# Storing the rows of each streamed unit so that 16 transfer engines read one 64 KB stretch together

### What does this kernel compute?

```python
h = rms_norm(x, pre_norm_w)
z = h @ w_in                      # 2048 columns in, all branches' projections out
# A: y_ret = silu(rg) * group_norm(retention(rq, rk, rv))       8 heads of 128
# B: y_dsa = silu(ag) * top-128 attention(aq, ak, av, indexer)  8 heads of 128
# C: y_mem = silu(mg) * attention(mq, rms_norm(mem) @ w_mem_kv) 4 heads of 256
merged = (sigmoid(g_ret) * (y_ret @ w_up_ret) + sigmoid(g_dsa) * (y_dsa @ w_up_dsa)
          + sigmoid(g_mem) * (y_mem @ w_up_mem))
out = x + rms_norm(merged @ w_o, post_norm_w)
```

### Which lines change?

Inside a unit, row `8e + i` of before (e from 0 to 15, i from 0 to 7) is stored as row `16i + e`, and the transfer's source is read in the order e, i, so that each row lands in the same partition as before. The first index of the source pattern now has 16 entries, each of 8 rows that lie 64 KB apart; before, each group of 8 rows was 32 KB of consecutive memory. Nothing else differs.

```diff
@@ unit(u), on SyncE
-                sp.dma_start(raw_place(u), stream[u]).then_inc(raw_in[slot], 16)
+                sp.dma_start(raw_place(u), stream[u].rearrange("(i e) n -> e i n", e=16)).then_inc(raw_in[slot], 16)
@@ lay_out(inputs), on the host
-        stream[u] = part.reshape(P, UNIT)
+        stream[u] = part.reshape(16, 8, UNIT).transpose(1, 0, 2).reshape(P, UNIT)
```

### What did one profiled run look like?

One profiled execution on the slowest core, in us unless ns is written; L12 is line 12 of the kernel. 1 busy time (PEld: TensorE's weight loads), 2 busy tenths in 40 slices (PEclk: granted clock), 3 DMA queues, 4 the chain that ended last, 5 costly groups with the idle time before them and its releaser, 6 DMA issues.

```text
span 710.2 us, 9252 instructions; the slowest of 8 cores (704.7 to 710.2 us)
## 1 busy us (share of the span) xinstructions
PE 632.2 (89%) x3898; PEld 370.9 (52%) x3898; DVE 163.1 (23%) x302; ACT 131.0 (18%) x198; POOL 61.8 (9%) x46
## 2 busy tenths in 40 slices
PE   4468989999999999996999999999999999875673
PEld 0024555556666666663666666667777465510110
DVE  1221312112342324677200006011322200010102
ACT  0221212210112222120321211134122121100000
POOL 1022412210000001000000000024011000000000
PEclk9899999999999999996999999999999999997998
DMA  8999999999988999993899999999999999999992
GB/s 263 341 329 330 337 327 333 335 331 334 323 265 258 303 319 317 301 333 142 251 306 311 325 323 292 309 333 335 323 338 332 328 336 320 341 334 309 337 330 72
DMA packets 60552, 218.47 MB, mean 308 GB/s; under 512 B 6880, under 2 KB 7136, under 8 KB 60384
## 3 DMA queue, kind: packets, MB, share of 16 engines
q1 hardware_dynamic: 60512, 217.89, 94.4%
HBM read 217.34 MB, written 0.52 MB: 307 GB/s over the span
## 4 chain that ended last, share of the span: by engine, by line
PE 57%; DMA 23%; issue 10%; DVE 4%; POOL 3%; SPq 1%; ACT 1%; DVEq 0%; ACTq 0%; POOLq 0%
PE ps L792 21%; DMA raw<-stream 21%; PE ps L815 9%; PE ps L908 4%; PE ps L887 4%; PE ps L843 3%; PE ps L888 3%; PE ps L889 3%; DMA x_rows<-own_rows 3%; PE ps L844 2%; PE ps L845 2%; POOL sqs L574 2%; POOL xl L560 1%; PE ps L965 1%; SPq L519 1%
## 5 line engine op out<-in xcount | busy, mean ns | idle before, releaser
L792 PE MATMUL ps<-raw,own 128*64 128x512 f32 x832 | 220.0, 626 | 31.2 <-DMA raw<-stream 31.1
L815 PEld LDWEIGHTS ps<-q,raw 128*128 128x128 f32 x768 | 90.5, 192 | 18.0 <-DMA raw<-stream 8.8
L792 PEld LDWEIGHTS ps<-raw,own 128*64 128x64 f32 x832 | 47.1, 138 | 93.9 <-DMA raw<-stream 54.6
L815 PE MATMUL ps<-q,raw 128*128 128x64 f32 x768 | 93.2, 274 | 2.0 <-DMA raw<-stream 1.3
L560 POOL TENSOR_TENSOR xl<-raw,xh 128x224 fp32r<-128x224 f32 x24 | 31.9, 1330 | 483.8 <-ACT xh L620 483.8
L686 ACT ACTIVATE ut<-ps,nw 128x512 f32<-128x512 f32 (+1 forms) x48 | 29.6, 616 | 159.2 <-PE ps L889 159.2
L1175 DVE SCALAR_TENSOR_TENSOR tr<-ps,nw,tr 128x512 fp32r<-128x512 f32 (+1 forms) x48 | 31.7, 660 | 118.6 <-ACT tr L668 118.4
L843 PE MATMUL ps<-xh,tr 128*128 128x256 f32 (+3 forms) x160 | 55.3, 346 | 0.0
L668 ACT ACTIVATE tr<-ps,nw 128x512 fp32r<-128x512 f32 (+1 forms) x48 | 29.5, 614 | 137.3 <-PE ps L815 137.3
L887 PE MATMUL ps<-pt_hi,xh 128*128 128x256 f32 (+3 forms) x160 | 54.6, 341 | 0.0
L908 PEld LDWEIGHTS ps<-raw,ut 128*64 128x64 f32 x768 | 43.4, 137 | 20.0 <-issue 16.7
(11 more groups left out here) (166 smaller groups left out, 429.6 us busy)
## 6 DMA issues: line engine op xcount, KB each, us to landing
raw<-stream SPq DMA_DIRECT2D x408, 512.0 KB, 11.6
x_rows<-own_rows SPq DMA_DIRECT2D x1, 1024.0 KB, 19.2
ik_raw<-ikw SPq DMA_DIRECT2D x1, 640.0 KB, 20.3
x_t<-own_t SPq DMA_DIRECT2D x1, 512.0 KB, 3.8
x_again<-own_rows SPq DMA_DIRECT2D x2, 256.0 KB, 15.5
post_b<-post_w SPq DMA_DIRECT2D x2, 256.0 KB, 17.2
out<-o_rows SPq DMA_DIRECT2D x4, 128.0 KB, 2.4
cst<-consts SPq DMA_DIRECT2D x1, 66.0 KB, 3.6
```

Of the source, the lines that this page charges most:

```text
L792: ins = mm(ps[T * par:T * par + T, p % 2, :], rows[:, k, :], w[:, GC * par:GC * par + GC], start=k == 0, stop=k == units_of(name) - 1)
L815: ins = mm(dst, w[:, P * n:P * n + P], q, start=first, stop=last)
```

### How long did it take before?

| what | value |
|---|---|
| time, median of 3 runs | 715.18 us (713.69 to 716.98) |
| the profiled execution: its own time | 712.44 us |
| the profiled execution: span of the slowest core | 710.2 us |
| spans of the 8 cores | 704.7 to 710.2 us |
| TensorE busy | 632.2 us, 89% of the span |
| queue q1, share of 16 transfer engines | 94.4% |
| moved | 218.47 MB, mean 308 GB/s |
| one unit, from issue to landing, median | 11.6 us |

### What happened to the run time?

Slower: a run takes 20.3% more time than it did.

| what | before | after |
|---|---|---|
| time, median | 716.08 us (4 runs, 713.69 to 728.63) | 860.64 us (4 runs, 856.74 to 878.22) |
| ratio of times | | 1.203 (95% interval 1.200 to 1.206) |
| the profiled execution: its own time | 712.44 us | 862.30 us |
| the profiled execution: span of the slowest core | 710.2 us | 860.1 us |
| spans of the 8 cores | 704.7 to 710.2 us | 796.5 to 860.1 us |

The ratio leaves out the slowest execution of each kernel (728.63 and 878.22 us), which lay over 1.5% above the fastest one.

The account below looks back on a forecast made before the run. The prediction took the kernel as bound in turn by full transfer engines (18 to 100 us, after 600 us) and TensorE (200 to 300, 400 to 600 us). 715.2 - 1.5 = 713.7 us, range 701 to 722 us.

Parts of the forecast that it names:

- The stream binds from 18 to 100 us and after 600 us, TensorE in between.: TensorE waits 58.3 us for the stream at L792: 17.2 us from 18 to 100 us, 25.2 us after 600 us.
- The change moves no work ... Only the source addresses that the 16 engines read at one moment lie closer together.: Stream loads: still 408 units of 512 KB, 4 KB rows into the same partitions, same waits; only source addresses differ.
- A doubled issue cost for three dimensions stays hidden.: Queue's issue of a unit: 0.33 us, even doubled, hides behind the 1.6 us a unit takes at 333 GB/s.
- Either the engines or the memory set the rate; if the memory does, neighbouring rows may be read quicker.: Full stretches: engines setting the rate, no change; memory, 2% higher rate saves about 4 us; weighed, 1.5 us taken off.
- The strongest way to slower: engines meeting on one part of memory, a rate 4% lower, 735 us.: Stream's 654 us would become 680 us, some 20 us coming through; chance of slower by over 0.5%: 0.21.

### Why was the prediction wrong?

**The outcome and its cause.** The change made the kernel 20% slower (860.64 us against 716.08). The main cause is not the order of the rows in memory but the form that the source pattern took with it: its first index has 16 entries of 8 rows instead of 128 of one. With that form the 16 transfer engines are full but carry about 252 GB/s on the slowest core instead of 333 (from 18 to 100 us; 252 to 299 over the eight cores, against 331 to 334), and the 218 MB of the stream then need the whole span. With 32 entries as first index instead of 16, and rows scattered in the same manner, the kernel took 726.48 us. With 16 entries and rows consecutive in groups of 8 it took 856.49 us (826.19 to 869.41). So the form with 16 is the main cause. The scattering is not, though some microseconds of it are not excluded, and of the 13 us that the kernel with 32 still lost only a slower start is known.

**What the 16 does.** This part is inferred. The packet times fit sharing by pairs. In the kernel before 83% of the 4 KB packets take at most 165 ns (median 159). In the change 98% lie between 165 and 330 ns, twice the undisturbed time being 318. That is what two engines would show that now and then, not always, take turns on one path. With units loaded in two halves of 64 partitions, pattern of two dimensions and memory order as before, the same times came back (264 ns, 895.25 us). That points to the partitions that are filled together; the number of transfers doubled as well, and was not doubled alone. Which partitions each engine fills, with 16 entries or with 32, no trace shows. The Trainium skill, "DMA: Bandwidth & Descriptors", section "The descriptor swizzle", says that in a transfer to 128 partitions an engine gets 4 partitions and the 4 that lie 32 further on, so that each engine keeps one port of the on-chip memory to itself. The undisturbed packets of before agree with it; whether it holds for the change's pattern, no run shows. The Trainium skill, "SBUF — State Buffer", section "Door 1: The DMA port swizzle", puts partitions 0 to 63 behind 8 of 16 ports and gives about 27 GB/s for one port. Here 4096 bytes in 159 ns are 25.8 GB/s, which agrees. Eight ports at that pace would be 206 GB/s, an estimate. The halves fell only to 250 GB/s, so by this account two halves would be in flight at once for part of the time. By that section's table a plain split into 16 groups of 8 neighbours would put each engine on two ports that another engine uses as well, which the longer packets of the change would fit.

**Step by step.**

- *The stream binds from 18 to 100 us and after 600 us, TensorE in between.* Right for the kernel before. It also set the price of a slower stream, and this was judged right: of 26 us that a rate 4% lower would add to the stream, some 20 were to come through. At 253 GB/s the 218.47 MB take 208 us longer than at 333, and 150 us of it came through, nearly the same share.
- *"The change moves no work ... Only the source addresses that the 16 engines read at one moment lie closer together."* This is the step that failed. Packets and bytes are indeed the same (60552, 218.47 MB), but the diff changed a second thing beside the addresses, the form of the pattern. The prediction counted that form only at the issue and put its effect on the time of a 4 KB packet at nothing; the median packet went from 159 to 251 ns. That the form works by how it deals out the rows to the engines is inferred, and so is the picture of 16 engines that read one 64 KB stretch together.
- *A doubled issue cost for three dimensions stays hidden.* The issue rose from 0.33 to 0.54 us, within what was allowed for. It was mostly hidden: the kernel with 32 as first index has the same issue and lost 13 us in all. It is not wholly hidden at the start, where the first 11 units took 12.36 us to issue in that kernel and 10.85 us in the change, instead of 6.80.
- *Either the engines or the memory set the rate; if the memory does, neighbouring rows may be read quicker.* Neither branch named the third possibility, that the pattern's form slows the engines, be it at the receiving side (inferred) or elsewhere. The order in memory matters little here: with 68 KB between rows, in the old form, the kernel took 719.64 us beside 720.01 for before, at 325 instead of 333 GB/s in a full stretch.
- *The strongest way to slower: engines meeting on one part of memory, a rate 4% lower, 735 us.* The direction was right, the cause was wrong and the size too small: the rate fell by 24% on the slowest core (333 to 252 GB/s), and with the 16 groups of rows 36 KB apart it still fell to 253 GB/s. The 218.47 MB at 253 GB/s are 864 us.

**How the loss shows in the trace.** TensorE's waits for the stream grew from 60.0 to 156.9 us and its busy time from 632.2 to 684.5 us, together 149.2 of the 149.9 us of span. The busy part goes with a lower granted clock beside the longer waits (0.78 instead of 0.94 from 18 to 100 us, 0.924 instead of 0.968 in the mean). By the mean clock that is some 30 of the 52.3 us, an estimate; the rest was not taken apart.

### What carries over to other kernels?

An edit of a transfer's source pattern is two edits: the addresses, and the form of the pattern. Here it was the form after merging that counted, not the form as written: rows 8 KB apart, written as 16 groups of 8, merged to 128 rows and kept the short issue and the 159 ns packet. For a load to 128 partitions like this one, keep the first index at 128 (32 lost 13 us, 16 some 145), and move the wanted order into the host's layout or into strides of a two-dimensional pattern. When the transfer engines are full and the rate falls with bytes and packets unchanged, compare the times of single packets. In both slow forms here the median rose to 1.6 or 1.7 times the undisturbed one, with under 1% above 330 ns, which looks like engines sharing a path; before, a few packets were long and the rest undisturbed.

### What did the runs show of the hardware?

- With 8 cores streaming 4 KB rows in the pattern [128][1024], a core's 16 engines moved, from 18 to 100 us, 331 to 334 GB/s with the rows of a unit consecutive, 325 to 328 with rows 68 KB apart, and 301 to 325 with rows 8 KB apart (323 to 333 from 600 to 640 us).
- The same bytes in a pattern with a first index of 16 went at 251 to 253 GB/s on the slowest core, in three layouts (rows in groups of 8, and 64 or 68 KB apart); the other cores moved 247 to 317 GB/s in that stretch.
- Two transfers of 64 partitions per unit went at 247 to 250 GB/s on the slowest core, against 324 to 333 for one of 128.
- The issue took 0.33 us for [128][1024], 0.54 us for [16][8][1024] and [32][4][1024], and 0.60 us for each of two transfers [64][1024].
- Cores drew apart in the slow form: spans of 796.5 to 860.1 us with the same work, against 704.7 to 710.2 us. Why some cores lose more was not looked into.
